# A hybrid decoder step on eight cores: short set-up, the input weights in six pieces, the sample's own projections as a stream of the mixer, one score buffer for attention and five rotating PSUM banks

### What is the reference?

```python
def hybrid_layer(x, c, past_k, past_v, s0, ...):
    mod = (jax.nn.silu(c) @ w_ada + b_ada)[:, None, :]
    sh1, sc1, gt1, sh2, sc2, gt2 = jnp.split(mod, N_MOD, axis=-1)
    h = rms_norm(x, g_attn_norm) * (1.0 + sc1) + sh1
    proj = h @ w_in                       # 1024 x 3592: q, k, v | q, k, v of DeltaNet | beta, a | z
    q = rms_norm(q_sb.reshape(hs), g_q)
    k = rms_norm(k_sb.reshape(hs), g_k)
    # stick-breaking attention, 8 heads x 64, blocks of 128 queries:
    #   z = q k / 8 + bias; later = reversed exclusive cumsum of log_sigmoid(-z)
    #   att = exp(log_sigmoid(z) + later); out = att v
    o_sb = rms_norm(sb_attention(q, k_all, v_all, sb_bias, q_offset), g_sb_out)
    # gated DeltaNet, 4 heads x 128: causal conv, silu, chunked delta rule (triangular solve)
    o_dn, s_new = gated_delta_rule(qd, kd, vd, beta, log_a, s0)
    x = x + gt1 * (concat(o_sb, o_dn) @ w_out)
    h2 = rms_norm(x, g_ffn_norm) * (1.0 + sc2) + sh2
    up, new_ffn_buf = causal_dwconv(h2 @ w_up, ffn_buf, w_ffn_conv)
    u, gate = jnp.split(up, 2, axis=-1)
    return x + gt2 * ((jax.nn.silu(gate) * u) @ w_down), k, v, s_new, new_dn_buf, new_ffn_buf
```

### What was edited?

The set-up keeps the constants and the first two parts of the modulation. `w_ada` is loaded in four pieces with a semaphore each, and `w_in` in six (`WIN`), of which each projection waits for its own (`w_in_at`); SyncE has no `join`. The silu of the condition is computed with ScalarE alone (Exp, Ln, Exp). The sample's own projections and self attention become a new stream "q" of the main part, on rotating banks, and the small load of the page table has a semaphore of its own. Attention has one score buffer, `ZS` on `Z2[0]`: the query-key product of unit n waits for the last exponential of unit n-1, not n-2. The banks `zq[2]` and `zq[3]` join the rotation of the mixer (five banks, no longer three). `ORDER` is new for all engines: in the PE's, 206 of the 864 letters a and b stand behind the first feed-forward letter, where 51 stood before; in the ScalarE's 214 of 912, where 53 stood.

```diff
@@
     Z2 = [top.enter_context(nc.psum_tensor("z2%d" % k, [128, 1024], F32)) for k in range(2)]
+    ZS = z4(Z2[0][:, :])
...
-        for x, (k, v, n) in enumerate(MODS):
-            pe.wait_ge(*d_w[k].at("w"))
+        for x, (k, n, v) in enumerate(MODS):
+            pe.wait_ge(*d_wa[x // 2].at("w"))
             pe.wait_ge(*sd.at("scE1"))
...
-        pe.wait_ge(*sp_.at("h"))
-        tb = pt[1][:, :].bitcast(BF16)
-        for dc in range(DC):
-            ins = pe.transpose(out=tb[:, dc * 128:(dc + 1) * 128], in_=hs0[:, dc * 128:(dc + 1) * 128], identity=identb)
-        ins.then_inc(*se.tick("hT"))
...
-        proj(po[0], 512, "k")
-        proj(po[1], 1024, "v")
-        pe.wait_ge(*sd.at("kf"))
-        proj(po[0], 0, "q")
...
     def setup_act(act):
-        act.wait_ge(*d_sm.at(14))
+        act.wait_ge(*d_cv.at("cv"))
+        act.activation(out=ex[:], in_=cv[:], func=AF.Exp, scale=-1.0).then_inc(*sa.tick("e"))
+        act.wait_ge(*sa.at("e"))
+        act.activation(out=ex[:], in_=ex[:], func=AF.Ln, bias=1.0).then_inc(*sa.tick("l"))
+        act.wait_ge(*sa.at("l"))
+        act.activation(out=ex[:], in_=ex[:], func=AF.Exp, scale=-1.0).then_inc(*sa.tick("ex"))
+        act.wait_ge(*d_sm.at(9))
         act.activation(out=sv[:, 320:324], in_=sv[:, 320:324], func=AF.Exp).then_inc(*sa.tick("al"))
...
+    WIN = ((2048, 2560), (2560, 3080), (1536, 2048), (512, 1536), (3080, 3592), (0, 512))
+    d_wi = d_w + [d_wq]
+
+    def w_in_at(c0):
+        for k, (n0, n1) in enumerate(WIN):
+            if n0 <= c0 < n1:
+                return d_wi[k].at("w")
...
-        for k in range(2):
-            pool.dma_start(out=wada[k], in_=wv[:, :, k * D:(k + 1) * D]).then_inc(*d_w[k].tick("w"))
-        for k, (n0, n1) in enumerate(((0, 1536), (1536, 3072), (3072, INC))):
-            pool.dma_start(out=winb[:, :, n0:n1], in_=wi[:, :, n0:n1]).then_inc(*d_w[2 + k].tick("w"))
+        pool.memset(rstds[:], 0.0).then_inc(*sp_.tick("ssq"))
+        for x in range(4):
+            k, n = x // 2, x % 2
+            pool.dma_start(out=wada[k][:, :, n * 512:(n + 1) * 512], in_=wv[:, :, k * D + n * 512:k * D + (n + 1) * 512]).then_inc(*d_wa[x].tick("w"))
+        for k, (n0, n1) in enumerate(WIN):
+            pool.dma_start(out=winb[:, :, n0:n1], in_=wi[:, :, n0:n1]).then_inc(*d_wi[k].tick("w"))
...
         def project(g, H, q, c0, n=512):
             pe.wait_ge(*g.vacant())
+            pe.wait_ge(*w_in_at(c0))
             for dc in range(DC):
...
-                if n >= 2:
-                    pe.wait_ge(*att_act.at("x", n - 2))
+                if n:
+                    pe.wait_ge(*att_act.at("x", n - 1))
                 pe.wait_ge(*kv_dma[n % NR].at(n))
                 for h in range(4):
-                    ins = pe.matmul(z4(Z2[n % 2][:, :])[:, h, q0:256], lhsT=hs(kvr[n % NR], h), rhs=QTa[Q % 2][:, hg * 4 + h, q0:256], start=h % 2 == 0, stop=False, skip_group_check=True)
+                    ins = pe.matmul(ZS[:, h, q0:256], lhsT=hs(kvr[n % NR], h), rhs=QTa[Q % 2][:, hg * 4 + h, q0:256], start=h % 2 == 0, stop=False, skip_group_check=True)
                 ins.then_inc(*qk_pe.tick(n))
                 yield
...
+        def own():
+            def turned(g, src, count):
+                for k in range(count):
+                    ins = pe.transpose(out=g.bf[:, k * 128:(k + 1) * 128], in_=hs(src, k), identity=identb)
+                ins.then_inc(g.full, 1)
+            g = bank("qh")
+            pe.wait_ge(*g.vacant())
+            pe.wait_ge(*self_pool.at("h"))
+            turned(g, hs0, 8)
+            yield
+            for what, c0 in (("qk", 512), ("qv", 1024), ("qq", 0)):
+                g = bank(what)
+                pe.wait_ge(*g.vacant())
+                pe.wait_ge(*self_act.at("hT"))
+                pe.wait_ge(*w_in_at(c0))
+                for dc in range(DC):
+                    ins = pe.matmul(g.ap, lhsT=hT0[:, dc, :], rhs=winb[:, dc, c0:c0 + 512], start=dc == 0, stop=dc == DC - 1)
+                ins.then_inc(g.full, 1)
+                yield
...
-                act.activation(out=z4(att[n % 2])[:, :, q0:256], in_=z4(Z2[n % 2][:, :])[:, :, q0:256], func=AF.Exp).then_inc(*att_act.tick("x", n))
+                act.activation(out=z4(att[n % 2])[:, :, q0:256], in_=ZS[:, :, q0:256], func=AF.Exp).then_inc(*att_act.tick("x", n))
...
-    FIRST = [sd.at("idx")] * 3 + [att_act.at("x", NU - 2)] * 2 + [att_act.at("x", NU - 1)] * 2 + [att_dve.at("of", NU - 1)]
+    FIRST = [sd.at("idx")] * 3 + [att_act.at("x", NU - 1)] * 2 + [sd.at("m7")] * 2 + [att_dve.at("of", NU - 1)]
...
             program["setup"][name](eng)
-            program["join"](eng, program["SETUP"])
+            if name != "sp":
+                program["join"](eng, program["SETUP"])
             weave(program["main"][name](eng), ORDER["main"][name])
```

More of the change, by code:

```diff
@@ L384, in describe @@
     ltincl, ones = lt1[:, 0:128], lt1[:, 128:256]
+    rstds, ss8s, rs8s = sb(p1, "rstds", [128, 1], F32), sb(p1, "ss8s", [128, 8], F32), sb(p1, "rs8s", [128, 8], F32)
+    xt = sb(p1, "xt", [128, D], F32)
+    ssq = sb(p1, "ssq", [128, NB], F32)
+    oa = sb(p1, "oa", [128, 512], F32)
+    hst = sb(p1, "hst", [128, 4, 128], BF16)
+    hT0 = AR[:, 0:1024].rearrange("p (a b) -> p a b", a=DC)
+    xs = AR[:, 6400:8448].bitcast(F32)
+    etos = AR[:, 8448:8960]
+    ms1 = [SK[:, k * 2048:(k + 1) * 2048].bitcast(F32) for k in range(2)]
+    f5s, kns = [svp[0][:, k * 1024:(k + 1) * 1024].bitcast(F32) for k in range(2)]
+    hs0, knbs, qnbs = svp[1][:, 0:1024], svp[1][:, 1024:1536], svp[1][:, 1536:2048]
+    late = QTa[1][:].rearrange("p a b -> p (a b)")
+    spos, KTs, Vs = late[:, 0:1024], late[:, 1024:1536].rearrange("p (a b) -> p a b", a=4), late[:, 1536:2048]
+    brow = oa[:].bitcast(BF16)
+    sm01, smneg = hst[:, 0, :], hst[:, 1, :]
     c0 = p1.enter_context(contextlib.ExitStack())
-    wada = [t.rearrange("p (a b) -> p a b", a=DC) for t in (wide[:, :], AR[:, 0:8192])]
+    wada = [t.rearrange("p (a b) -> p a b", a=DC) for t in (wide[:, :], early[:, 0:8192])]
     cv = sb(c0, "cv", [17, D], F32)
     ctm = sb(c0, "ctm", list(CT_MAIN.shape), F32)
-    xs = sb(c0, "xs", [128, D], F32)
     kvf = sb(c0, "kvf", [128, 256], F32)
@@ L525, in describe @@
     d_w = [Ticks(sem("w_dma%d" % k), [("w",)], 16) for k in range(5)]
+    d_wq = Ticks(sem("wq_dma"), [("w",)], 16)
+    d_wa = [Ticks(sem("wa_dma%d" % k), [("w",)], 16) for k in range(4)]
     d_cv = Ticks(sem("d_cv"), [("cv",)], 16)
     d_ct = Ticks(sem("d_ct"), [(k,) for k in range(2)], 16)
-    d_sm = Ticks(sem("d_sm"), [(k,) for k in range(15)], 16)
+    d_sm = Ticks(sem("d_sm"), [(k,) for k in range(10)], 16)
+    d_tap = Ticks(sem("d_tap"), [(k,) for k in range(4)], 16)
+    d_pt = Ticks(sem("d_pt"), [("pt",)], 16)
@@ L537, in describe @@
[L537 to L540, removed]
@@ new lines, in describe @@
+    sd = Ticks(sem("set_dve"), [(k,) for k in ("eps", "cbf", "ntri", "lt1", "scb", "scT", "scE0", "scE1", "gq8", "negA", "kv", "bx0", "bhi", "bx1", "bx2", "bx3",
+                                               "brow", "sm01", "smneg", "sct", "tap", "iof", "ptf", "idx0", "idx", "m0", "m2", "m1", "m3", "a4", "m4", "a6", "m6", "a5", "m5", "a7", "m7")])
+    sp_ = Ticks(sem("set_pool"), [(k,) for k in ("ssq", "QT", "io")])
+    SETUP = [sa, sd, sp_, se, d_cv, d_ct, d_sm, d_tap, d_pt, d_xs, d_ba] + d_wa
@@ L581, in setup_pe @@
         ins.then_inc(*se.tick("scT"))
-        for x, (k, v, n) in enumerate(MODS):
-            pe.wait_ge(*d_w[k].at("w"))
+        pe.wait_ge(*d_tap.at(3))
+        for t in range(4):
+            ins = pe.transpose(out=pt[1][:, t * 12:(t + 1) * 12], in_=tapa[:, t, :], identity=idf[0:12, 0:12])
+        ins.then_inc(*se.tick("tap"))
+        for x, (k, n, v) in enumerate(MODS):
+            pe.wait_ge(*d_wa[x // 2].at("w"))
             pe.wait_ge(*sd.at("scE1"))
@@ L613, in setup_pe @@
[L613 to L635, removed]
-            pe.wait_ge(*sa.at("x", hf))
-            for p_ in range(2):
-                pr = hf * 2 + p_
-                ins = pe.matmul(og[:, p_ * 256:(p_ + 1) * 256], lhsT=Vs[:, pr * 128:(pr + 1) * 128], rhs=etos[:, p_ * 256:(p_ + 1) * 256], start=p_ == 0, stop=p_ == 1, skip_group_check=True)
-            ins.then_inc(*se.tick("o", hf))
@@ L822, in describe @@
     init_dve = Ticks(sem("init_dve"), [(k,) for k in ("cx", "H0", "sincl", "srow")])
-    init_pool = Ticks(sem("init_pool"), [(k,) for k in ("qh", "rec", "rest", "q1")])
+    init_pool = Ticks(sem("init_pool"), [(k,) for k in ("rec", "rest", "qh", "q1")])
     go_pool = Ticks(sem("go_pool"), [("go",)])
@@ L894, in describe @@
     fr_pool = Ticks(sem("front_pool"), [("y", j) for j in CONV_J])
-    fr_dma = [Ticks(sem("front_dma%d" % k), [(k,)], 16) for k in range(2)]
+    fr_dma = Ticks(sem("front_dma"), [("dnc",)], 16)
     dcs_dma = Ticks(sem("dcs_dma"), [("dcs",)], 16)
@@ L1136, in front_io, with self_io @@
             yield
+        def self_io():
+            sp.wait_ge(*self_pool.at("kn"))
```

(162 more changed lines are left out.)

433 lines of the change are left out of this document (176 added, 257 removed).

### What did one profiled run look like?

The page is one execution under the profiler, slowest core; times in us unless marked ns, Lnnn a source line. Parts: engine busy times, 40 slices in busy tenths (PEclk is TensorE's granted clock), DMA queues, the critical chain, the costliest instruction groups (busy, mean ns, idle before and its releaser), DMA issues.

```text
span 2935.2 us, 68022 instructions; the slowest of 8 cores (2877.1 to 2935.2 us)
## 1 busy us (share of the span) xinstructions
PE 2384.1 (81%) x26547; PEld 1639.0 (56%) x26547; DVE 1972.8 (67%) x4457; ACT 1960.4 (67%) x3760; POOL 998.1 (34%) x882
## 2 busy tenths in 40 slices
PE   0556688888889889989888988886767999999984
PEld 0234365556666666656656656654434666666652
DVE  2466687777677677777677666544425877888874
ACT  0133475675777888888988888877767665566551
POOL 0133443343243343333242242321213434444432
PEclk9768799999999999999999999989878999999998
DMA  9546511233444444443453444696774354445624
GB/s 157 104 77 110 134 50 45 65 92 72 89 108 106 103 100 92 109 105 90 114 113 84 97 94 126 134 183 148 148 160 109 102 153 145 144 151 160 177 83 122
DMA packets 245455, 334.19 MB, mean 114 GB/s; under 512 B 34612, under 2 KB 194796, under 8 KB 244959
## 3 DMA queue, kind: packets, MB, share of 16 engines
q1 hardware_dynamic: 180591, 223.38, 26.0%
q0 software_dynamic: 64544, 106.46, 22.9%
HBM read 386.05 MB, written 55.92 MB: 151 GB/s over the span
## 4 chain that ended last, share of the span: by engine, by line
PE 42%; ACT 18%; DVE 15%; DMA 10%; issue 9%; POOL 3%; SPq 2%; another core or an unknown queue 1%; DVEq 0%; ACTq 0%; POOLq 0%
PE pt L156 18%; PE z L156 13%; PE po L156 12%; ACT AR L156 9%; DVE early L156 3%; DVE AR L156 2%; SPq L156 2%; ACT early L156 2%; DVE C L156 2%; DVE sc L156 2%; ACT Fc L156 1%; DMA pti<-ptab 1%; DMA xr<-x1d 1%; DMA rec<-krec 1%; POOL E L156 1%
## 5 line engine op out<-in xcount | busy, mean ns | idle before, releaser
L156 ACT ACTIVATE AR<-z 128x1024 bf16<-128x1024 f32 (+2 forms) x606 | 577.7, 963 | 137.3 <-PE z L156 122.5
L156 PE MATMUL z<-AR,cbf 128*128 128x512 bf16 (+1 forms) x1120 | 315.2, 402 | 25.6 <-ACT AR L156 19.9
L156 ACT ACTIVATE AR<-AR 128x1024 bf16<-128x1024 bf16 (+3 forms) x299 | 305.9, 1023 | 20.8 <-DVE AR L156 17.9
L156 DVE TENSOR_TENSOR AR<-AR 128x1024 bf16<-128x1024 bf16 x256 | 203.8, 796 | 114.3 <-ACT AR L156 88.0
L156 POOL TENSOR_TENSOR E<-E,C 128x512 f32<-128x512 f32 (+1 forms) x99 | 123.1, 1243 | 221.8 <-ACT E L156 221.8
L156 DVE SCALAR_TENSOR_TENSOR early<-pt,wdc,early 128x256 f32<-128x256 f32 (+1 forms) x378 | 172.1, 460 | 29.3 <-ACT early L156 23.0
L156 DVE SCALAR_TENSOR_TENSOR C<-z,wfc,C 128x256 f32<-128x256 f32 x348 | 163.2, 480 | 40.7 <-ACT C L156 35.0
L156 PE MATMUL z<-QTa,AR 128*128 128x256 bf16 (+1 forms) x1152 | 177.2, 280 | 5.6 <-DMA AR<-krec 3.3
L156 PE MATMUL pt<-winb,early 128*128 128x512 bf16 (+1 forms) x784 | 171.5, 363 | 9.9 <-DVE rec L156 1.9
L156 POOL DMA_INDIRECT wide<-cache_k,s_idx x64 | 66.8, 1044 | 324.5 <-PE pt L156 255.2
L156 PEld LDWEIGHTS z<-AR,cbf 128*128 128x128 bf16 x1120 | 99.5, 103 | 116.9 <-ACT AR L156 31.7
(11 more groups left out here) (579 smaller groups left out, 6354.4 us busy)
## 6 DMA issues: line engine op xcount, KB each, us to landing
AR<-krec SPq DMA_DIRECT2D x288, 192.0 KB
wdn<-wdnd SPq DMA_DIRECT2D x198, 256.0 KB, 3.5
xt<-xp SPq DMA_DIRECT2D x47, 512.0 KB, 4.1
krec<-rec SPq DMA_DIRECT2D x32, 384.0 KB
xr<-x1d SPq DMA_DIRECT2D x34, 256.0 KB, 4.1
wide<-w_ada POOLq DMA_DIRECT2D x16, 512.0 KB, 10.4
x1d<-xt SPq DMA_DIRECT2D x16, 512.0 KB, 3.4
yp<-yo SPq DMA_DIRECT2D x32, 256.0 KB, 2.5
```

The costliest lines, as they stand in the source:

```text
L156: ins = make(*a, **kw)
```

### How long did it take before?

| | |
|---|---|
| time, median of 3 runs | 2938.44 us (2928.08 to 3045.15) |
| the profiled execution, span of its slowest core (core 1) | 2935.2 us |
| spans of the 8 cores | 2877.1 to 2935.2 us |
| PE busy | 2384.1 us, 81% |
| DVE busy | 1972.8 us, 67% |
| ACT busy | 1960.4 us, 67% |
| POOL busy | 998.1 us, 34% |
| DMA | 334.19 MB, mean 114 GB/s |

### Faster or slower?

The kernel now needs 4.7% less time.

The kernel after takes 2807.31 us (median of 4 runs, 2796.99 to 2844.74). Against the kernel before the ratio is 0.9532, with a 95% interval of 0.9496 to 0.9567: about 137 us off 2938. Some executions of either kernel take longer, with the four cores of one die granted a lower clock (2844.74 us is one, at 0.91), and the ratios leave out those that are clearly longer for it. The forecast was 2865 us, 73 us under 2938; 2807 lies 8 us under the low end of its range. The direction was right and the size was short by nearly half.

A forecast was written before the change was run, and what follows sets the result against it. It took the kernel's front as bound by latency, not by an engine. Gains of 30 to 35, 10 to 15 and 30 to 40 us, less 15, were put at about 73: 2938 to 2865 us, range 2815 to 2930.

The forecast's parts named there:

- The set-up ends earlier: Front of the kernel: main part starts near 75 us, 45 us earlier, of which 30 to 35 us are kept.
- Two more rotating banks: First 300 us, PE busy 33 of 50 us at best: two more banks let more streams overlap, 10 to 15 us.
- The one score buffer: Mixer: next query-key product joins the score chain, about 5.2 us a unit, not 4.9; mostly hidden, 15 us charged.
- Attention units moved behind the seam: Seam of mixer and feed-forward, 2000 to 2400 us: some 50 units fill PE gaps there, 30 to 40 us gained.
- The sum of 73 us: Whole kernel: the gains less the score buffer's charge take about 73 us off 2938, giving 2865 us.
- A slower kernel if the score chain sets the pace: Whole mixer: each unit costs 0.6 us more, 170 against 75 gained, near 3030 us; slower by over 2%: 0.10.

The follow-up runs named there:

- the old-sequence run: Kernel after with only `ORDER` changed, woven from the sequence of before (one score buffer, five banks): 3073.84 us, no ratio; profiled span 3024.0 us.
- two layouts of one sequence: Kernel after with old attention buffers, banks and sequence, stream q woven in: letters behind it moved at most five places, 2972.42 us; up to 60, 3012.59 us.

### Why the prediction had the direction right and the size short

The main cause of the 137 us is the new sequence, in which attention and the feed-forward part overlap. Two kernels had the same one score buffer, the same five banks and an order laid out in the same way from a list of durations. The one with 68 attention units behind the first feed-forward work ran in 2891.6 us, the one with about 20 in 3024.0: 132 us. The overlap of the two parts was 499 us in one and 41 in the other. Up to 2100 us their PE had done nearly the same, 21022 and 20911 of 26547 matmuls; what was left took 792 us in one and 924 in the other. In the kernel after itself, with 52 of these units put back in one block ahead of the feed-forward part, the time rose from a ratio of 0.9532 to 1.0507, 286 us; that is an upper bound, since nothing filled the block's gaps. Between the kernels before and after, the overlap grows from 25 to 501 us, and from 2100 to 2400 us PE is busy 278 of 300 us where it was 240. The 132 us belong to the whole new sequence and not to the seam alone: it also moves the sample's attention to its cache. Of its 64 key gathers the kernel before starts 10 to 13 in each 300 us from 600 to 2100; the kernel after starts 59 between 900 and 1800.

Step by step:

- **The set-up ends earlier, and 30 to 35 us are kept, from 45.** The start was right: the first products of the main part that are not of the new stream stand at 73.56 us and stood at 127.26, 54 us earlier. What is kept is shown for half of that. With the sample's own chain put in front again, which delays those products by 27 us, the kernel lost 25 us of PE work in its first 300 us and ended 26 us later by the profiles, 52 us by the ratios (0.9709 and 0.9532). The other half, the page table and the pieces of `w_ada`, was not tried alone.
- **Two more rotating banks bring 10 to 15 us, in the first 300 us.** This term was mis-sized, as it looked at the front only. With one score buffer in both, five banks ran in 3024.0 us and three in 3157.9: 134 us, or 114 by the mean of the eight cores, won through most of the mixer (PE busy 342 of 400 us against 313 between 300 and 700 us, 526 of 600 against 504 from there to 1300).
- **The one score buffer costs 15 us, since moved units and other streams hide it.** Mis-sized as well, the other way: with three banks in both, one buffer against two cost 131 us by the ratios (1.0699 and 1.0253) and 161 by the spans, and ScalarE's wait for score products rose from 132 to 316 us. In the kernel after, it is 253 us against 123 before. Bank and buffer terms were equally wrong and nearly cancel: together they are 27 us to the bad in the old sequence, where the forecast had about zero. That the sum of the two came out near zero as forecast is luck, and 27 us is less than the 35 us by which two layouts of one sequence differed.
- **Attention units moved behind the seam bring 30 to 40 us.** This is the step that failed. The new sequence is worth 132 us. The term was sized by the PE's idle time in one stretch, 88 us between 2000 and 2400, of which a part was to be filled. That idle time was not filled: 83 us of it stand between 1800 and 2000 us in the kernel after. What the term left out is what the units leave behind. Each one taken out lets the mixer end earlier, and the nearly lone attention at the end of the old sequence, a chain between PE and ScalarE at a clock of 0.52 (2150 to 2200 us of the old-sequence run), goes. In the pair with 132 us between them the first feed-forward product moved by 229 us (2327.7 to 2098.6), while the rest of the kernel behind it grew by 97. In the kernels before and after it moved by 240 us (2254 to 2014), of which the shorter set-up has a part, and the rest grew by 111.
- **The sum of 73 us.** The terms, 30 to 35, 10 to 15 and 30 to 40 less 15, add up to 55 to 75 us with 65 in the middle; 73 is near their top. The slip was to the right side.
- **A slower kernel if the score chain sets the pace.** The mechanism is real. In the block of lone attention a unit took 6.31 us, more than the 5.2 that were forecast, as the clock was granted at 0.50 there and the same four products took 1.89 us and not 1.04. The kernel after escapes it by hardly letting attention run alone. The Trainium skill, page "TensorE: Matmul & The Clock Gate", section "HAM oscillation — how this bites in real kernels", describes a kernel whose groups of products are parted by waits for loads, so that each group starts at the low clock. The trace agrees in kind, with waits for ScalarE in place of loads (1.2 and 1.8 us in each unit): the clock stood at 0.50 for 200 us, with PE busy 105 of them.

The terms as measured, 26 to 52 us for the sample's chain and 132 for the sequence less 27 for buffers and banks, give 131 to 157 us where 137 were measured. This sum is a rough one: it has nothing for the rest of the set-up, and its last two terms come from kernels laid out by the list of durations, which made the new kernel 3% slower (2891.6 us and 2805.8). What stays open: what the whole short set-up does to the kernel before alone. Such a kernel took 1.3% more time than before, but its order was laid out anew, and the set-up's part of that cannot be told.

### What carries over to other kernels?

Price the removal of a stretch of work by what it lets end earlier, not by the idle time at the place that it goes to: a chain that two engines pass to each other should lie beside work that is bound by something else, for its whole length. When PSUM banks are taken from one user and given to another, price both sides from the whole stretch; each was worth over 110 us here, and the net of 27 us said nothing of either. A sequence tuned as a whole may not take small repairs: with the steps of its streams moved by at most 40 places in `ORDER`, each to where a list of durations had it ready first, the kernel took 86 us more.

### What did the runs show of the hardware?

A chain between PE and ScalarE that stood alone ran at the low clock, which made it longer. The granted clock fell to 0.50 for 200 us with PE busy 105 of them, and each unit's two products grew from 1.6 to 2.9 us, so that a ring of about 5 us (an estimate: 6.31 less those 1.3) took 6.3.

The longest waits left in the kernel after are for the gathers of the sample's cached keys (the chain of waits, start us, us, what):

```profile
1823.36 35.83 DMA wide<-cache_k,s_idx
...
1864.45 48.80 DMA wide<-cache_k,s_idx
```

PE is busy 54 of 100 us from 1800 to 1900. In all it waited 55 us for such gathers, and 3 us in the kernel before, which spreads them over the mixer. GpSimd issues seventeen loads of the output and up-projection weights from 1819 to 1850 us, among them and behind them these gathers, and the DMA engines spend 93% of the time from 1815 to 1920 us on the software queue. That the weights hold up the gathers was not tried; in the kernel before, a gather stands behind eleven such loads too (1898 us), and its order left it the time.
